# Opening and first projection of a two-block transformer kernel: one stage in place of two, with another order of loads

**Profiler page.** The page is one execution under the profiler, slowest core; times in us unless marked ns, Lnnn a source line. Parts: engine busy times, 40 slices in busy tenths (PEclk is TensorE's granted clock), DMA queues, the critical chain, the costliest instruction groups (busy, mean ns, idle before and its releaser), DMA issues. The chain is left out here.

```text
span 1237.8 us, 16422 instructions; the slowest of 8 cores (1225.2 to 1237.8 us)
## 1 busy us (share of the span) xinstructions
PE 1046.3 (85%) x6456; PEld 854.4 (69%) x6456; DVE 579.1 (47%) x1150; ACT 444.1 (36%) x926; POOL 90.7 (7%) x158
## 2 busy tenths in 40 slices
PE   0469999997999998999899999788985996728997
PEld 0328779995899887965577888644764776728963
DVE  0581147545113755347837754657898412104411
ACT  0870153355312345335612322335772430103310
POOL 2000003000003000011032112100000000001100
PEclk9979998997999999999999999889986988868999
DMA  9900200022010002336031105600222204974982
GB/s 260 286 1 1 68 1 1 1 69 69 1 69 1 1 1 70 98 100 189 1 105 36 35 2 174 202 1 1 68 69 69 69 1 135 271 140 127 284 270 68
DMA packets 94323, 105.68 MB, mean 85 GB/s; under 512 B 34571, under 2 KB 60619, under 8 KB 94119
## 3 DMA queue, kind: packets, MB, share of 16 engines
q1 hardware_dynamic: 62566, 103.05, 26.8%
q10 hardware_dynamic: 31616, 1.56, 1.7%
q0 software_dynamic: 64, 0.02, 0.0%
HBM read 102.92 MB, written 0.64 MB: 84 GB/s over the span
## 5 line engine op out<-in xcount | busy, mean ns | idle before, releaser
L451 PE MATMUL banks<-chunk_hi,h_hi_at 128*128 128x256 f32 (+1 forms) x384 | 119.0, 310 | 3.6 <-DVE chunk_lo L558 2.6
L452 PE MATMUL banks<-chunk_lo,h_hi_at 128*128 128x256 f32 (+1 forms) x384 | 117.1, 305 | 0.0
L453 PE MATMUL banks<-chunk_hi,h_lo 128*128 128x256 f32 (+1 forms) x384 | 117.1, 305 | 0.0
L2667 PE MATMUL banks<-ffn_inT,weights_at 128*128 128x130 f32 x704 | 84.0, 284 | 38.5 <-DVE ffn_conv L2680 29.6
L2667 PEld LDWEIGHTS banks<-ffn_inT,weights_at 128*128 128x128 f32 x704 | 83.7, 200 | 38.8 <-issue 38.8
L451 PE MATMUL banks<-h_hi_at,chunk_hi 128*128 128x512 f32 x224 | 90.3, 403 | 5.2 <-DVE chunk_lo L558 3.1
L452 PE MATMUL banks<-h_lo,chunk_hi 128*128 128x512 f32 x224 | 88.5, 395 | 0.0
L453 PE MATMUL banks<-h_hi_at,chunk_lo 128*128 128x512 f32 x224 | 88.2, 394 | 0.0
L451 PEld LDWEIGHTS banks<-chunk_hi,h_hi_at 128*128 128x128 f32 x384 | 75.4, 196 | 8.4 <-DVE chunk_lo L558 3.0
L452 PEld LDWEIGHTS banks<-chunk_lo,h_hi_at 128*128 128x128 f32 x384 | 75.3, 196 | 2.5
L453 PEld LDWEIGHTS banks<-chunk_hi,h_lo 128*128 128x128 f32 x384 | 75.1, 196 | 2.6
(11 more groups left out here) (463 smaller groups left out, 2159.0 us busy)
## 6 DMA issues: line engine op xcount, KB each, us to landing
weights_at<-in_w_in SPq DMA_DIRECT2D x13, 2048.0 KB, 10.6
weights_at<-in_w_up SPq DMA_DIRECT2D x22, 1024.0 KB, 11.6
ada_weights<-in_w_ada SPq DMA_DIRECT2D x4, 2048.0 KB, 26.8
weights_at<-in_w_out SPq DMA_DIRECT2D x4, 2048.0 KB, 14.2
weights_at<-in_w_down SPq DMA_DIRECT2D x4, 2048.0 KB, 9.9
x_tiles<-in_x SPq DMA_DIRECT2D x2, 2048.0 KB, 14.5
ada_gate_weights<-in_w_ada SPq DMA_DIRECT2D x2, 2048.0 KB, 16.3
x_ring<-in_x SPq DMA_DIRECT2D x8, 512.0 KB, 3.6
```

What stands on the lines that cost most here:

```text
L451: nc.tensor.matmul(out, a_hi, b_hi, start=start, stop=False)
L452: nc.tensor.matmul(out, a_hi, b_lo, start=False, stop=False)
L453: return nc.tensor.matmul(out, a_lo, b_hi, start=False, stop=stop)
L2667: ins = nc.tensor.matmul(bank(n), w[:, b, c0:c0 + P], k.hnT[:, b, :], start=(b == 0), stop=(b == KB - 1))
```

**Old kernel.**

- median of 3 runs: 1252.25 us (1244.21 to 1260.81)
- profiled execution, its time: 1239.52 us
- its span, slowest core (core 5): 1237.8 us
- spans of the eight cores: 1225.2 to 1237.8 us
- mean granted TensorE clock: 0.921 to 0.935
- TensorE busy in the span: 1046.3 us (85%)
- VectorE, ScalarE busy: 579.1 us (47%), 444.1 us (36%)
- DMA in the first 62 us (2 of 40 slices): 260 and 286 GB/s, busy share 0.99

**Task.**

```python
c_act = silu(c)                                   # c: (1, 1024)
ada = c_act @ w_ada + b_ada                       # w_ada: (1024, 3072)
shift, scale, gate = split(ada, 3)
h = rms_norm(x) * (1 + scale) + shift             # x: (1024, 1024)
p = h @ w_in                                      # w_in: (1024, 3600)
qa, ka, va, lra, ga, ... = split_columns(p)       # 256, 256, 512, 16, 512, ...
log_alpha = log_sigmoid(lra @ w_gla_gate2 + b_gla_gate) / 16
o_a = chunk_gated_linear_attn(qa * 64 ** -0.5, ka, va, log_alpha)
# ... two more mixers, the output product, then the second block
```

**Change tried.** The two stages become one, `stage_opening`. The sync queue loads the weights of the first half's shift and scale (2 x 2 MB), then x in four transfers, the q/k weights, the second half's shift and scale weights, and, once all squares are summed, the next two chunks of w_in. The small vectors are loaded as 28 rows of 128 numbers and turned by one TensorE transpose. Shift and scale rows are made by TensorE (`rows`): the eight blocks are added in four groups of 32 output partitions, and four thin products (`cols`) add the groups and turn the row into a column. x isn't divided; each 128x128 piece of it is multiplied by a diagonal matrix that holds 1/rms, which turns and divides at once. ScalarE stores the turned pieces of the first half of the features, VectorE those of the second. `lra` is also made in groups of 32 partitions, in two halves. The first six jobs go block by block (`pe_block`): block b of all six as soon as block b of `hT` is split. The second half's rows and columns are made between blocks 2 and 3 and after block 3, and the second half of `hT` is modulated after that.

Core of the diff (the deleted bodies of the two old stages are in the listing above; declarations and the masks of GpSimd are cut):

```diff
-def weigh_rows_dve(nc, dve, ready, w, cact, total, step):
...
-def stage_input(nc, k):
...
+    def pe_block(self, pe, lo, hi, b):
+        for j in range(lo, hi):
+            job = self.jobs[j]
+            parts = self.split[job["chunk"]]
+            parts.wait(pe, b)
+            ins = split_product(self.nc, self.k, self.bank(j), job, parts, b)
+            if b == KB - 1:
+                ins.then_inc(self.done, 1)
...
-def stage_gla_projection(nc, k):
+def stage_opening(nc, k):
...
     m = k.gla = Mixer(k, "gla", 128)
-    p = k.place
-    lra_w, gate2 = k.lra_w, k.gate2
-    lraT = p("lraT", [RANK, T], 100)
+    p, s = k.place, lambda n: k.sem(n)
+    x, junk = p("x_tiles", [P, NT, D], 72), p("square_scratch", [P, NT, D], 176)
+    ada = [p(f"ada_weights_{c}", [P, KB, 512], kb) for c, kb in enumerate((104, 120, 136, 152))]
...
+    lra_w, gate2, lra_rows = p("lra_w", [P, KB, 32], 216), p("gate2_w", [P, 256], 7), p("lra_rows", [P, 512], 100)
...
+    vec_rows = p("vector_rows", [28, P], 219)
+    ccol, bcol, bias, k.norm_gains, cact = (k.small[:, lo:hi] for lo, hi in ((32, 40), (40, 56), (56, 58), (58, 60), (240, 248)))
...
+    FIRST = 6
     with nc.Block() as block:
         @block.sync
         def _(sp):
+            ada_load = lambda c: sp.dma_start(ada[c][:, :, :], wd[:, (0, 2, 1, 3)[c] * 512:(0, 2, 1, 3)[c] * 512 + 512].rearrange(
+                "(k p) n -> p k n", p=P)).then_inc(ada_in[c], 16)
+            ada_load(0)
+            ada_load(1)
+            for q in range(4):
+                sp.dma_start(x[:, 2 * q:2 * q + 2, :], xd[2 * q:2 * q + 2].rearrange("i p d -> p i d")).then_inc(x_in[q], 16)
+            k.w.load_up_to(sp, k.c_qka)
+            ada_load(2)
+            ada_load(3)
+            sp.wait_ge(summed, NT)
             k.w.load_up_to(sp, k.c_ga)
...
+            for n_row, row in enumerate(range(0, P, 32)):
+                pool.memset(group_col[row:row + 1, :], 1.0).then_inc(cleared, 1)
+                pool.wait_ge(cleared, n_row + 1)
...
+            act.dma_start(vec_rows[0:8, :], k.c.rearrange("o (k p) -> (o k) p", p=P)).then_inc(vec_in, 16)
+            act.dma_start(vec_rows[8:24, :], k.b_ada[0, 0:2 * D].rearrange("(k p) -> k p", p=P)).then_inc(vec_in, 16)
+            act.dma_start(vec_rows[24:26, :], k.b_gla_gate[0].rearrange("(k p) -> k p", p=P)).then_inc(vec_in, 16)
+            act.dma_start(vec_rows[26:27, :], k.gla_norm_w).then_inc(vec_in, 16)
+            for half in range(2):
+                act.dma_start(vec_rows[27:28, 64 * half:64 * half + 64], k.hgrn_norm_w).then_inc(vec_in, 16)
+            act.wait_ge(pool_step.sem, 6)
+            act.dma_start(lra_w[:, :, 0:RANK], k.w_in[0][:, LRA:GA].rearrange("(k p) n -> p k n", p=P)).then_inc(lra_in, 16)
+            for group in range(4):
+                act.dma_start(gate2[32 * group:32 * group + RANK, :], k.w_gla_gate2[0]).then_inc(gate2_in, 16)
+            act.wait_ge(vec_st, 1)
+            nc.scalar.activation(cact, ccol, ACT.Silu).then_inc(silu_done, 1)
+            def store_turned(i):
+                act.wait_ge(turned, 2 * i + 1)
+                nc.scalar.activation(k.hT[:, 0:4, i * P:(i + 1) * P], bank((2 * i) % 4).rearrange("p (b t) -> p b t", t=P), ACT.Copy).then_inc(st_act, 1)
+            def rows_stored(c):
+                act.wait_ge(rows_mm, c + 1)
+                if c:
+                    act.wait_ge(cols_mm, c)
+                    act.wait_ge(cols_done, c)
+                nc.scalar.activation(ada_rows[:, :], bank(6), ACT.Copy).then_inc(rows_st, 1)
+            def rounded(half):
+                for b in range(4 * half, 4 * half + 4):
+                    act.wait_ge(modulated, b + 1)
+                    nc.scalar.activation(k.h_hi[b], k.hT[:, b, :], ACT.Copy).then_inc(h_rounded, 1)
+            rows_stored(0)
+            rows_stored(1)
+            for q in range(4):
+                act.wait_ge(x_in[q], 16)
+                for i in (2 * q, 2 * q + 1):
+                    nc.scalar.activation(junk[:, i, :], x[:, i, :], ACT.Square, accum_out=squares[:, i:i + 1]).then_inc(summed, 1)
+                act.wait_ge(mean, q + 1)
+                nc.scalar.activation(root[:, 2 * q:2 * q + 2], rms[:, 2 * q:2 * q + 2], ACT.Sqrt).then_inc(rooted, 1)
+                if q:
+                    store_turned(2 * q - 2)
+                    store_turned(2 * q - 1)
+            store_turned(6)
+            store_turned(7)
+            act.wait_ge(turned, 2 * NT)
+            rounded(0)
             split[k.c_qka].split_act(act)
-            for b in range(KB):
-                nc.scalar.activation(k.h_hi[b], k.hT[:, b, :], ACT.Copy).then_inc(h_rounded, 1)
+            rows_stored(2)
+            rows_stored(3)
+            rounded(1)
+            act.wait_ge(lra_mm, 2)
+            nc.scalar.activation(lra_rows[:, :], bank(7), ACT.Copy).then_inc(lra_st, 1)
             split[k.c_va].split_act(act)
-            act.wait_ge(lra_mm, KB)
-            for h in range(2):
-                nc.scalar.activation(lraT[:, h * 512:(h + 1) * 512], k.banks[0:RANK, 6 + h, :], ACT.Copy).then_inc(lra_st, 1)
-            run_stores_range(nc, proj, act, "act", 0, 10)
+            run_stores_range(nc, proj, act, "act", 0, FIRST)
+            run_stores_range(nc, proj, act, "act", FIRST, 10)
...
+            def rows(c):
+                pe.wait_ge(ada_in[c], 16)
+                pe.wait_ge(cols_done, c)
+                for b in range(KB):
+                    group = slice(32 * (b % 4), 32 * (b % 4) + 32)
+                    ins = nc.tensor.matmul(k.banks[group, 6, :], cact[:, b:b + 1].to_broadcast([P, 32]), ada[c][:, b, :],
+                                           start=(b < 4), stop=(b >= 4))
+                ins.then_inc(rows_mm, 1)
+            def cols(c):
+                pe.wait_ge(rows_st, c + 1)
+                for j in range(4):
+                    ins = nc.tensor.matmul(bank(6)[:, j:j + 1], ada_rows[:, j * P:(j + 1) * P], group_col[:, :], start=True, stop=True)
+                ins.then_inc(cols_mm, 1)
+            pe.wait_ge(built, 1)
             pe.wait_ge(vec_in, 96)
+            nc.tensor.transpose(bank(7)[:, 0:28], vec_rows[:, :], k.ident[0:28, 0:28]).then_inc(vec_turned, 1)
+            pe.wait_ge(silu_done, 1)
+            pe.wait_ge(cleared, 4)
+            rows(0)
+            cols(0)
+            rows(1)
+            cols(1)
+            for i in range(NT):
+                pe.wait_ge(diagonal, i + 1)
+                for g in range(2):
+                    if i >= 2:
+                        pe.wait_ge((st_act, st_dve)[g], i - 1)
+                    for b in range(4):
+                        f = (4 * g + b) * P
+                        ins = nc.tensor.matmul(bank((2 * i + g) % 4)[:, b * P:(b + 1) * P], x[:, i, f:f + P], diag[:, i, :], start=True, stop=True)
+                    ins.then_inc(turned, 1)
+            def lra(half):
+                pe.wait_ge(modulated, 4 * half + 4)
+                for b in range(4 * half, 4 * half + 4):
+                    for h in range(2):
+                        q = 2 * h + b % 2
+                        ins = nc.tensor.matmul(k.banks[32 * q:32 * q + 32, 7, :], lra_w[:, b, :], k.hT[:, b, h * 512:h * 512 + 512],
+                                               start=(b < 2), stop=(b >= KB - 2))
+                ins.then_inc(lra_mm, 1)
+            pe.wait_ge(lra_in, 16)
             for b in range(KB):
-                for h in range(2):
-                    ins = nc.tensor.matmul(k.banks[0:RANK, 6 + h, :], lra_w[:, b, :], k.hT[:, b, h * 512:(h + 1) * 512],
-                                           start=(b == 0), stop=(b == KB - 1))
-                ins.then_inc(lra_mm, 1)
-            pe.wait_ge(h_split, KB)
-            for j in range(8):
+                if b in (0, 4):
+                    lra(b // 4)
+                pe.wait_ge(h_split, b + 1)
+                proj.pe_block(pe, 0, FIRST, b)
+                if b in (2, 3):
+                    rows(b)
+                    cols(b)
+            for j in range(FIRST, 8):
                 proj.pe_split_jobs(pe, j, j + 1)
-            pe.wait_ge(lra_st, 2)
+            proj.pe_split_jobs(pe, 8, 9)
+            pe.wait_ge(gate2_in, 64)
             for g in range(2):
                 if g:
-                    for j in range(8, 10):
-                        proj.pe_split_jobs(pe, j, j + 1)
+                    proj.pe_split_jobs(pe, 9, 10)
                     pe.wait_ge(z_st, 2)
                 for h in range(2):
-                    nc.tensor.matmul(k.banks[:, 6 + h, :], gate2[:, g * P:(g + 1) * P], lraT[:, h * 512:(h + 1) * 512],
-                                     start=True, stop=True).then_inc(z_mm, 1)
+                    rows_of = slice(64 * h, 64 * h + 64)
+                    pe.wait_ge(lra_st, 1)
+                    nc.tensor.matmul(bank(6 + h), gate2[rows_of, g * P:(g + 1) * P], lra_rows[rows_of, :], start=True, stop=True).then_inc(z_mm, 1)
             for j in range(10, 16):
...
```

(144 more changed lines are left out.)

39 lines of the change are left out of this document (18 added, 21 removed).

**Effect.** The kernel now needs 1.3% less time.

The ratio of the changed kernel to the kernel before is 0.9865 (95% interval 0.9825 to 0.9905): about 17 us faster, 1.35%, which is less than 2%. The lowest times are 1225.90 and 1239.58 us, 13.7 us apart. The plain median of the changed kernel, 1247.65 us over 21 runs, holds runs in which some cores ran at a lower granted clock; the ratio leaves these out, and the profiled execution (1249.77 us) is one of them, so its span says nothing: its stages are compared up to about 550 us, where all eight cores still agree, and behind that by the median of the cores alone. The times of either kernel have a lowest group that stands 6 us or more apart from the next: 8 of 21 at 1239.6 to 1246.0 us before, 9 of 21 at 1225.9 to 1237.0 us with the change. Their medians, 1243.4 and 1231.3 us, are 12.2 us apart, at the lower end of the ratio's interval (12 to 22 us).

What follows compares the result with a forecast made beforehand. It took TensorE's 44 us of split products, starting at 91.3 us, as the bound; started at about 54 us, they end at 116 instead of 135.3, and 20 us carried to the end gives 1232 us, range 1218 to 1245.

Steps and rivals of the forecast that it cites:

- Step 1: Opening, before the split products: ScalarE's 20.02 us lra_w issue, the 15.57 us thin lra product and VectorE's weighted sums go.
- Step 2: Opening: loads in at about 32 us, turning done near 42, modulations near 46, split products starting at about 54 us.
- Step 3: Mid-opening: TensorE waits about 7 us, 79 to 86, for the second half; half clock costs 2 to 3 us.
- Step 4: Behind the q/k jobs, ending at 116 against 135.3 us: TensorE's work unchanged and dense, 20 us carried to the end.
- The way to the other side: Opening: ScalarE's queue stands again in lra_w's issue, delaying silu, first rows and squares: 1256 us; no separate chance given.

**Why the prediction was right in its number and wrong about the cause.**

The prediction said 1232 us (1218 to 1245), 20 us less than before; the ratio 0.9865 gives 17 us less (12 to 22). The times of either kernel have a lowest group apart from the rest (8 of 21 at 1239.6 to 1246.0 us before, 9 of 21 at 1225.9 to 1237.0 us with the change), and the medians of these groups are 12.2 us apart.

**What bought the time.** It is the loading of the small vectors as rows. In the kernel before, ScalarE's queue issued loads of c and a bias number by number, and the issue of the next load, lra_w, then stood for 20.02 us, so that ScalarE's first activation came at 34 us although x had landed at about 19 us. With that one part of the change put into the old kernel the issue took 0.41 us, the squares began at 11 us, the first split product came at 72.5 to 74.0 us instead of 90.5, and the kernel was as fast as with the whole change (ratio 0.9853, interval 0.9774 to 0.9931, against 0.9865; 14.0 us between the lowest groups of times against 12.2). x landed no sooner by it, so what it took away is the stand and not a shortage of bandwidth. With the vectors put back number by number in the changed kernel the ratio was 1.0105. On top of the rows the new stage structure brings nothing: with it the 16 jobs end at 166.8 us, without it and with the rows at 164.2 and 165.7. Its early blocks are worth 4.3 us at that point, and its order of loads and work costs 4.5 us. The landings in the old kernel are as late as the stand: c, 4 KB, took 18.3 us to land and the bias, 8 KB, 33.0 us. Why the next issue stands while they are on their way no run shows. The Trainium skill (DMA: Bandwidth & Descriptors, Rules for kernel authors) says that a strided last dimension becomes one descriptor for each element and asks to rearrange it. The trace agrees as far as it shows 4,746 packets for 0.10 MB on that queue in the first 45 us, and 1,130 for as many bytes with the rows.

**Step 1, what is removed.** The prediction named the 20 us stand first, but as one of three savings beside the thin lra products and VectorE's weighted sums, and took the gain as 44 us of products begun earlier. It didn't ask what the old structure would do without the stand. There x would be squared from 11 us and the weighted sums would follow the landing of their weights, which leaves little for the other parts to save. This is the step that failed: the cause was spread over the whole diff. The sum for the new kernel was followed step by step and came within 5 us up to the q/k jobs, but the same gain would have come without most of what it counts; as to the cause the number was luck.

**Step 2, the first product at 54 us.** It came at 58.2 us (median of the cores). The 4 us lie in one term. The prediction had x landed at about 32 us and the last of it turned near 42. The landing was so (the last of the four loads is issued at 10.9 us and takes at most 21.5 us), but it was not what the turning waited for: the products with diagonals are one piece of TensorE work of 17.1 us, from 28.2 to 45.3 us, the first 7.8 us of it at a granted clock of 0.66. It begins behind ScalarE's first squares, and these stand in ScalarE's queue behind the second row of the shift and scale vectors, until 23.9 us, not behind x. From the turned x to the first product the prediction had 12 us and the trace has 12.3, VectorE's order (four low parts of hT and only then the weights' low parts) included. With x loaded first the turning was hidden under the landing weights and the 16 jobs ended 4.5 us earlier (162.3 against 166.8 us), so the new order of loads and of the work behind them was no help.

**Step 3, the hole in the middle.** The prediction put TensorE's wait for the second half of hT at 79 to 86 us, with 2 to 3 us lost to half clock. TensorE stopped at 83 us, 25 us behind its first product as foreseen, and went on at 91.1, so the hole was 8 us and not 7: thin products at half clock (3.64 us where the first half has 2.43), and behind them the low parts. The granted clock of 74 to 91 us was 0.81. The clock falls behind idle time and comes back with work: the 3.64 us stand behind 3.3 us without work, and the first split products of the first half, behind a wait of 5.4 us, take 0.63 us each and the later ones 0.39. The Trainium skill (TensorE: Matmul & The Clock Gate, What's actually happening) calls the throttled state the default, which activity releases; the trace agrees by these numbers. With the early blocks taken out, 21 us of head start at the first product turned out to be worth 4.3 us at the last of the 16 jobs.

**Step 4, "behind it TensorE's work is unchanged and dense, and I carry the 20 us to the end".** The eight q/k jobs were 13.7 us earlier and all 16 jobs 15.4 us, not 20; at the gate products from w_ada, at 545 us, it was 11.4. Of the 6 us missing at the q/k jobs, 4 are the turning, 1 is the hole, and 1 comes from taking the slowest core's 135.3 us for the kernel before, where the median is 134.4. The merged stage leaves 48 semaphore clears in GpSimd's queue between the two stages. Before, 18 stood there, and those of the opening had been done in idle time. GpSimd's first instruction comes 2.5 us later, TensorE runs out of filler work for 2.1 us instead of 0.2, and the next 6 us run at a granted clock of 0.57 to 0.63 on the eight cores instead of 0.80 to 0.93, that is for the most part at the lower of its two levels, 1.2 GHz. With the clears moved one stage on, GpSimd started 3.7 us earlier and the point at 545 us came 6.8 us earlier. From there to the end the medians of the cores agree (679.6 and 679.5 us), so the traces give 11.4 us in all. The lowest groups of times give 12.2 us, and the interval of the ratio's 17 us begins at 12.

**The way to the other side.** A stand of ScalarE's queue in the new stage was priced at 1256 us. With the vectors put back number by number it cost more, ratio 1.0105 or about 1265 us. Silu, both rows and all squares stand behind it one after the other, and 5.9 us of it are a wait of VectorE for the last small load that this kernel alone has.

**What to carry to other kernels.**

When a diff has many parts, price each part alone on the old kernel before summing: here the loading of a few short vectors by rows carried all of a change that rebuilt two stages. Look for an engine whose first instruction waits for "issue" while its data has landed, and then at its own queue: here that was the cause, and cheap to mend. And ask what a foreseen wait really ends with: here x had landed, and the turning behind it was bound by TensorE. When two stages are merged, look at what the boundary does (clears, filler products), because what had been hidden in the first stage's idle time may now stand between the two.

**What the runs showed of the hardware that was not expected.**

- An issue on ScalarE's queue stood for 20.02 us (14.28 us in another kernel) behind loads of 1024 and 2048 single numbers, while the same load took 0.41 us behind loads of 28 rows in all.
- Even the 28 short rows, issued by 3.4 us, released TensorE only at 9.6 us in the changed kernel (8.9 to 11.2 us on the eight cores), beside the large loads.
- A semaphore clear on GpSimd took about 0.08 us (48 of them 3.7 us).
- Eight matmuls in four groups of 32 output partitions took 1.92 us at full clock and 3.64 us at half clock (the timeline counts two records for each), where 16 ungrouped thin ones took 15.57 us at a granted clock of 0.89.
